# An encoder block on eight cores: weights loaded in 1 MB pieces of 8 KB runs, and routing and gate sums moved into the expert loop

### Which function is being tuned?

```python
ada = silu(c) @ w_ada + b_ada                    # shift1, scale1, gate1, shift2, scale2, gate2
h = rmsnorm(x, g1) * (1 + scale1) + shift1
q, k, v, hq, ff, fb, hi, hg, ga, gb = split(h @ w_in)
y = sigmoid(ga) * (attn(q, k, v) @ w_branch_attn) + sigmoid(gb) * (hgrn2(...) @ w_branch_hgrn)
x = x + gate1 * (y @ w_out)
h2 = rmsnorm(x, g2) * (1 + scale2) + shift2
# PEER: 8 heads, 2 x 128 keys each, 16 experts a head and token
s1, s2 = (h2 @ peer_wq) scored against keys1, keys2
top 16 of s1, top 16 of s2, top 16 of their 256 sums -> expert index e, g = softmax(scores)
out = sum over the 128 experts of gelu(h2 . u[e]) * g * v[e]
x = x + gate2 * out
return rmsnorm(x, final_norm_g)
```

### What was edited?

- `PER` goes from 2 to 1. Each load is one place: 1 MB, in 8 KB runs, with its own semaphore. The host layout follows. The ring keeps its ten places.
- `EARLY` is gone. The ring's last load is the last piece of `w_query`, and all four `w_gate` blocks are issued by POOL behind the gathers and multiplied after pair 31.
- `route(1)` and `gates(1)` stand in DVE's pair loop ahead of the dot of pair 4, that is behind the fourth. ACT's `choice_exps(1)` moves behind the second Gelu.
- The half sums of the gate (and the spreading of the final norm's gain) become `spread_and_half`, in PE's pair loop ahead of pair 8, that is behind the eighth. ACT copies the gain behind the fifth Gelu.

```diff
-PER = 2
+PER = 1
-BLOCKS, FIRST, EARLY = 8, 4, 1
+BLOCKS, FIRST = 8, 4
+SPREAD_AT = TOPK // 2
...
-        for b in range(EARLY):
-            for m in range(0, HALVES, PER):
-                gate_at += stream("pe_used", a["w_gate"][b][:, m:m + PER, :, :])
...
-            for b in range(EARLY, BLOCKS - FIRST):
-                n = PAIRS + b - EARLY
+            for b in range(BLOCKS - FIRST):
+                n = PAIRS + b
                 buffer_free(n)
...
-            choice_exps(1)
-            act.wait_ge(S("fg_spread"), 1)
-            act.activation(fgq[:, :], ps[6][:, :], ACT.Copy).then_inc(S("fg_kept"), 1)
             for g in range(groups):
+                if g == 2:
+                    choice_exps(1)
+                if g == SPREAD_AT // GROUP + 1:
+                    act.wait_ge(S("fg_spread"), 1)
+                    act.activation(fgq[:, :], ps[6][:, :], ACT.Copy).then_inc(S("fg_kept"), 1)
...
-            def early_gates():
-
-                pe.wait_ge(S("h2rep_ready"), 4)
+            def spread_and_half():
+
                 pe.wait_ge(S("x1q_ready"), 1)
                 pe.wait_ge(S("consts_made"), CONSTS_MADE + 2)
                 pe.matmul(ps[6][:, :], sel[:, :], quarter[:, 1, :], start=True, stop=True).then_inc(S("fg_spread"), 1)
+                pe.wait_ge(S("cs_spread"), 1)
                 pe.wait_ge(S("ada_used"), 3 * KT + KT // 2)
                 at = slice(0, COLS * FIRST)
                 for g in range(NG):
                     pe.matmul(ps[1][OWN * g:OWN * g + OWN, at], sel[:, OWN * g:OWN * g + OWN], quarter[:, 0, at],
                               start=True, stop=False, tile_position=(0, OWN * g))
+                for g in range(NG):
                     mm = pe.matmul(ps[1][OWN * g:OWN * g + OWN, at], ones[:, 0:OWN], acc[:, GATE2 % 2, W // 2 * g:W // 2 * g + W // 2],
                                    start=False, stop=True, tile_position=(0, OWN * g))
                 mm.then_inc(S("gate_done"), 1)
-                pe.wait_ge(S("cs_spread"), 1)
-
-                for b in range(EARLY):
-                    for m in range(HALVES):
-                        c = gate_at[HALVES * b + m]
-                        landed(pe, c)
-                        gate_half(b, m, ring[:, c % RING, :, :].rearrange("p a n -> p (a n)")).then_inc(S("pe_used"), 1)
...
-            early_gates()
+            pe.wait_ge(S("h2rep_ready"), 4)
             pe.wait_ge(S("own_read"), N_OWN)
             for pair in range(PAIRS):
+                if pair == SPREAD_AT:
+                    spread_and_half()
                 if pair % GROUP == 0:
                     pe.wait_ge(S("fa_ready"), pair // GROUP + 1)
...
             route(0)
             gates(0)
-            route(1)
-            gates(1)
             dve.wait_ge(S("h2rep_ready"), 4)
...
             for pair_n in range(PAIRS):
+                if pair_n == 2 * GROUP:
+                    route(1)
+                    gates(1)
                 gathered(dve, pair_n)
```

More of the change, by code:

```diff
@@ L280, in stream @@
             return [len(chunks) - PER + n for n in range(PER)]
-        ada_at, all_at, own_at, gate_at = {}, [], {}, []
+        ada_at, all_at, own_at = {}, [], {}
         next_ada = [0]
@@ L1062, in _ @@
             bank7_free(pe, "x2")
-            for b in range(EARLY, BLOCKS - FIRST):
+            for b in range(BLOCKS - FIRST):
                 for m in range(HALVES):
                     pe.wait_ge(S(f"gate_in{b}{m}"), 16)
-                    mm = gate_half(b, m, rows_of(PAIRS + b - EARLY, m))
+                    mm = gate_half(b, m, rows_of(PAIRS + b, m))
                 mm.then_inc(S("gate_done"), 1)
@@ L1437, in residual @@
             def residual(n, first, end):
-                dve.wait_ge(S("gate_done"), 1 + end - FIRST - EARLY)
+                dve.wait_ge(S("gate_done"), 1 + end - FIRST)
                 at = slice(COLS * first, COLS * end)
```

### What does the profiler show before the change?

The page is one execution under the profiler, slowest core; times in us unless marked ns, Lnnn a source line. Parts: engine busy times, 40 slices in busy tenths (PEclk is TensorE's granted clock), DMA queues, the critical chain, the costliest instruction groups (busy, mean ns, idle before and its releaser), DMA issues.

```text
span 973.6 us, 7533 instructions; the slowest of 8 cores (964.5 to 973.6 us)
## 1 busy us (share of the span) xinstructions
PE 637.1 (65%) x3188; PEld 258.0 (27%) x3188; DVE 284.5 (29%) x391; ACT 105.6 (11%) x192; POOL 56.9 (6%) x60
## 2 busy tenths in 40 slices
PE   1574579678978797779778897674677522222226
PEld 0031133223433333334333263231233200000004
DVE  1002042354244316342440220000203634343432
ACT  0110020001110001001022332100112100000001
POOL 2000000000000000000000000000002122222210
PEclk9787588889979798889879989767567555555556
DMA  9999999999999999999999999999999999999994
GB/s 279 338 335 334 337 342 326 335 337 337 331 341 329 342 341 332 336 342 341 329 339 339 339 341 337 340 337 342 335 340 332 351 323 343 342 343 342 340 336 157
DMA packets 22940, 322.78 MB, mean 332 GB/s; under 512 B 2549, under 2 KB 2678, under 8 KB 2810
## 3 DMA queue, kind: packets, MB, share of 16 engines
q1 hardware_dynamic: 17144, 246.70, 75.1%
q0 software_dynamic: 5472, 73.40, 22.0%
q10 hardware_dynamic: 290, 2.20, 0.8%
HBM read 322.03 MB, written 0.26 MB: 331 GB/s over the span
## 4 chain that ended last, share of the span: by engine, by line
DMA 68%; PE 25%; DVE 4%; issue 1%; ACT 1%; SPq 0%; POOL 0%; DVEq 0%
DMA ring<-uv_dram,eidx 15%; DMA ring<-w_ada_dram 14%; PE ps L691 12%; DMA ring<-w_query_dram 6%; DMA ring<-w_k_dram 5%; DMA ring<-w_i_dram 5%; DMA ring<-w_gb_dram 5%; PE ps L705 4%; DMA ring<-w_brb_dram 3%; DMA ring<-w_out_dram 3%; DMA ring<-w_maj_dram 3%; DMA ring<-w_min_dram 3%; DMA ring<-w_half_dram 3%; DMA ring<-w_v_dram 2%; PE ps L1058 2%; DVE acc L1104 2%
## 5 line engine op out<-in xcount | busy, mean ns | idle before, releaser
L691 PE MATMUL ps<-ring,hT 128*128 128x512 f32 x576 | 284.3, 656 | 79.5 <-DMA ring<-w_i_dram 18.4
L691 PEld LDWEIGHTS ps<-ring,hT 128*128 128x128 f32 x576 | 119.9, 212 | 238.7 <-issue 150.6
L1104 DVE SCALAR_TENSOR_TENSOR acc<-ring,cs,acc 128x2048 f32<-128x2048 f32 x45 | 105.8, 2351 | 130.0 <-DMA ring<-w_ada_dram 127.0
L1058 PE MATMUL ps<-ring,fa 128*32 128x512 f32 x208 | 47.1, 1042 | 86.7 <-DVE fa L1422 86.7
L1428 DVE CUSTOM_DVE_ANT_0 ring<-ring,h2rep 128x2048 f32<-128x2048 f32 x26 | 59.7, 2295 | 88.1 <-DMA ring<-uv_dram,eidx 88.1
L753 PE MATMUL ps<-ring,csb 128*32 128x512 f32 x256 | 50.9, 939 | 46.6 <-DMA ring<-w_ada_dram 46.5
L705 PE MATMUL ps<-ring,hT 128*32 128x512 f32 x448 | 58.9, 653 | 9.3 <-DMA ring<-w_gb_dram 9.3
L431 POOL DMA_INDIRECT ring<-uv_dram,eidx x26 | 39.7, 1528 | 103.1 <-PE ps L1058 78.2
L721 PEld LDWEIGHTS ps<-consts,ps_sb 128*128 128x128 f32 x224 | 33.9, 231 | 27.6 <-issue 27.5
L1058 PEld LDWEIGHTS ps<-ring,fa 128*32 128x32 f32 x208 | 8.3, 161 | 123.8 <-DVE fa L1422 103.4
L1058 PE MATMUL ps<-rows,fa 128*32 128x512 f32 x48 | 10.9, 1001 | 45.3 <-DVE fa L1422 44.5
(11 more groups left out here) (271 smaller groups left out, 382.8 us busy)
## 6 DMA issues: line engine op xcount, KB each, us to landing
ring<-w_ada_dram SPq DMA_DIRECT2D x40, 2048.0 KB, 25.3
ring<-w_ga_dram SPq DMA_DIRECT2D x8, 2048.0 KB, 21.4
ring<-w_gb_dram SPq DMA_DIRECT2D x8, 2048.0 KB, 23.2
ring<-w_out_dram SPq DMA_DIRECT2D x8, 2048.0 KB, 29.7
ring<-w_query_dram SPq DMA_DIRECT2D x8, 2048.0 KB, 27.2
ring<-w_k_dram SPq DMA_DIRECT2D x4, 2048.0 KB, 26.4
ring<-w_q_dram SPq DMA_DIRECT2D x4, 2048.0 KB, 21.5
ring<-w_v_dram SPq DMA_DIRECT2D x4, 2048.0 KB, 24.8
```

Source lines behind the costliest of these rows:

```text
L691: mm = pe.matmul(ps[t][:, :], hT[:, 4 * j + k, P * t:P * t + P], ring[:, c % RING, k, :], start=(j == 0 and k == 0), stop=(j == 3 and k == 3))
L1058: mm = pe.matmul(ps[2][OWN * g:OWN * g + OWN, :], fa[:, (pair // GROUP) % 2, pair % GROUP, :], rows_of(pair, 1)[:, W * g:W * g + W], start ...
L1104: ins = dve.scalar_tensor_tensor(d, w, cs[:, k:k + 1], d, ALU.mult, ALU.add)
```

### What were the times without the change?

| | |
|---|---|
| median of 3 runs | 975.16 us (971.61 to 976.07) |
| the profiled execution, its own time | 975.27 us |
| its span, slowest core (core 4) | 973.6 us |
| spans of the eight cores | 964.5 to 973.6 us |
| PE busy | 637.1 us (65%) |
| DVE busy | 284.5 us (29%) |
| moved by DMA on core 4 | 322.78 MB, mean 332 GB/s |
| granted TensorE clock, mean of core 4 | 0.769 |

### What was predicted before the run?

The prediction took memory shared by each pair of cores as the bound. Its terms were all 0 but -0.7 us for PE's early block: 975.27 + 0 - 0.7 = 974.6 us, range 966 to 982.

### Did it help?

New time over old: 0.9924, so faster.

| | before | after |
|---|---|---|
| median | 975.05 us (970.71 to 982.31, 9 runs) | 967.84 us (965.57 to 969.05, 9 runs) |
| ratio, 95% interval | | 0.9924 [0.9898, 0.9949] |
| spans of the eight cores | 964.5 to 973.6 us | 962.6 to 966.8 us |

The changed kernel is 7.2 us faster, 0.76%. That is more than the 0.5% which the prediction set for "same", and the interval doesn't touch 1. The time is inside the range of the prediction; the likeliest case, "same", did not come, and rival C's time (966) is the nearer one.

The account below looks back on a forecast made before the run.

Parts of the forecast that it names:

- "same": Outcome class for the whole kernel: 970.3 to 980.0 us, not told from no change; chance 0.48.
- rival C: Weight loads: shorter runs read faster, or the finer ring shortens the loop; 974.6 - 8.7 = 966 us, chance 0.28.
- Bytes: Whole kernel: none added or removed, the gate's 2.1 MB moves from SP's queue to POOL's; 0 us.
- Half the run length, twice the loads: SP's weight loads: memory's rate for 8 KB runs taken as unchanged; 0 us, bounds +7.3 to -8.7.
- No gate block ahead of the gathers: Switch from weights to gathers: less load cover while DVE routes, but 6.5 us remain; 0 us.
- rival D: Switch to gathers runs dry: gathers flow only after the weights end; 6.5 us gap, 981 us, chance 0.08.
- PE's early block out of the way: Gathers: the seventh is issued earlier, ending the shortage at 772 to 780 us; saves 0.7 us (0.2 to 1.3).
- Second routing: DVE's pair loop, behind the fourth dot: pair 4's dot up to 8.4 us later, unnoticed by DMA; 0 us.
- half sums: PE's pair loop, behind the eighth pair: hold PE 9.9 us, next group about 1.1 us late; 0 us.
- The tail: After the last gather: four gate blocks follow instead of three, PE keeps up; 0 us, +3.3 if exposed.

Follow-up runs that it names:

- the first trace: The unchanged kernel before, in the profiled execution that the prediction was read from; 975.27 us.
- light before: The kernel before with 15 of every 16 products of the second token tile left out in the weights for all tokens; 963.43 us, ratio 0.9887.
- light after: The changed kernel with 15 of every 16 products of the second token tile left out in the weights for all tokens; 966.29 us, ratio 0.9922.
- experiment 6: The changed kernel with the first gate block again ahead of the gathers: 966.23 us; then also with the last 66 chunks in 2 MB loads: 964.42 us.
- the change's second trace: The changed kernel run again, unchanged, beside the kernel before on the same chip; 966.01 us, ratio 0.9904.
- the moves alone: The changed kernel with `PER = 2`, so 2 MB loads in 16 KB runs and the rest of the change kept; 975.47 us, ratio 1.0006.
- second and third trace of before: The kernel before run again twice, unchanged; 973.24 us, ratio 0.9976, and 973.04 us, ratio 1.0011.
- `PER = 1` only: The kernel before with 1 MB loads in 8 KB runs, all else unmoved, gate block still ahead of the gathers; 966.60 us, ratio 0.9911.
- gate block kept: The changed kernel with the first gate block again the ring's last load, multiplied ahead of pair 0; 966.23 us, ratio 0.9919.
- mixed: The changed kernel with the first gate block ahead of the gathers and the last 66 chunks in 2 MB loads; 964.42 us, ratio 0.9898.

### Why was the prediction wrong in its likeliest case?

**Bytes**: held, 322.79 MB against 322.78.

**Half the run length, twice the loads: predicted 0 in a range of +7.3 to -8.7 us; it was nearly all of the 7.2 us gained.** This is the step that failed. The sum treated the change of `PER` as a question of how fast memory serves 8 KB pieces, and bounded that with the gate blocks at the end. The answer to that question is about 0 (8 KB runs in 2 MB loads: 0.9988), and 1 MB loads in 8 KB runs are if anything the slower ones where nothing starves (339.6 to 340.5 in 500 to 700 us, against 340.4 to 342.5 for 2 MB loads in 16 KB runs, and 338.9 in the first trace). What counted was the ring. I named it in half a sentence of rival C and dismissed it with "share 1.00 leaves no gap that a finer ring could fill". So C came true by its second half, and not by the first, the order of addresses, on which I had put most of its argument. Its size, -8.7, was right by coincidence: it was derived from addresses. That the measured time lies in the range is luck for the same reason, as only this bound took the range down to 966.

Why the trace misled: its share of 1.00 belonged to an execution with a granted clock of 0.86 in the heavy stretch. I read it as a property of the kernel and did not ask how much PE could slow down before the ring ran dry, although PE was busy 160 of 200 us there and the chain gave it 25%. At 0.87 PE had 20% of slack; at 0.79 it is 12% on the mean of the stretch (174 to 177 us of work in 200), and in its dense groups none.

What stays open: in that first trace the weights came at 337.5 GB/s in 100 to 500 *without* holes, and at 338.9 in 500 to 700, where the other two traces have 341.9 and 340.4; its gathers came at 339 to 343 (800 to 920 us), theirs at 341 to 347. Its time, 975.27, is near theirs, so that execution lost by a lower rate throughout what the others lost in holes. No run here explains the lower rate, nor shows that the 9 timed runs behind the ratio lost their time in holes rather than so. That `PER = 1` gained as much in the later runs, beside traces of before that do show the holes and a clock that is the usual one, speaks for it.

**More loads, and smaller ones.** The fixed cost for each DMA that the Trainium skill states (DMA: Bandwidth & Descriptors, Anatomy of one DMA; its figure there is fitted to DMAs that the general engine issues, and these loads are SP's) again didn't add up in line: 115 more loads, and a share of 1.00 in 100 to 700 [kernel after]. The Trainium skill's rule that larger DMAs fill bandwidth better (Perfetto Trace Analysis, DMA Optimizations) agrees with light before against light after (343.5 and 340.4) and with experiment 6, and not with the change as a whole: bandwidth while a load flows was worth under 1%, and the time in which no load could be issued was worth more.

**No gate block ahead of the gathers: predicted 0, with 6.5 us of cover; the cover was about 0.** The trace of the kernel before could have told it. I counted 8 whole chunks, 8.39 MB, behind the last landed chunk of the first half. SP's queue on core 4 in 719.1 to 780 us and in 737.4 to 780 us:

```profile
q1 hardware_dynamic: 559, 8.01, 39.7%
```

```profile
q1 hardware_dynamic: 146, 2.02, 13.7%
```

8.01 MB came, not 10.5 (8.39 and the gate's 2.1): loads that are issued together arrive together, so those behind the last landed one were partly here. When the first gather was issued 2.02 MB were left, about as much as the gate block holds. After the change 5.64 MB came on core 0 from 713 on (here 713 to 770), 16.6 us at 340 GB/s, and the first gather went out 16.5 us behind that core's 713.1:

```profile
q1 hardware_dynamic: 782, 5.64, 28.9%
```

So rival D's mechanism was there, on the cores that came late to routing. Its price was 2.1 us of shortage on core 0 and (340 - 325) x 20 / 340 = 0.9 us on the mean (0.5 us in the change's second trace, with 331 GB/s), not 6.5, since the first gather starts on time and only the tail of the weights is thin.

**PE's early block out of the way: predicted -0.7 (0.2 to 1.3).** The shortage at 770 to 800 vanished as said. Its cause was misread: the late gather is the sixth, not the seventh, and it waited for the slot in which the gate block lay, not for the first pairs' products (kernel after, and experiment 6). The seventh, which does need them, went out at 757 on core 0 and at 756.2 on core 4, before the 760 to 765 forecast, but only since the first gather was earlier too (729.7 and 725.5, not 737.4): it follows that one by 27 and 31 us, where the forecast had 23 to 28. From 329 to 345.5 GB/s on the mean it is 1.4 us against the first trace, and from 341, 0.4 us against the other two. The moves together came out at 1.0006. In the change's traces what this term gained and what the missing cover lost are each about 1 us or less. With the moves alone the cover was hardly missed (341 GB/s in 720 to 740 against 344 and 345 in the second and third trace of before), so that the one cancels the other is not shown; the times only say that their sum is within 0.3%.

**Second routing, half sums**: 0, held. `route(1)` starts at 765.7 on core 1 and ends at 773.8, pair 4's dot follows at 774.1, and the cores move 342 to 353 GB/s through it. The half sums stand behind pair 7's products at 794.0 to 796.9 on core 1, 3 us where I had allowed 9.9. They didn't wait before either: PE had no idle time between them. What the prediction overlooked is their order. Before, a product of `quarter` and one of `acc` alternate in each quarter of PE's columns; after, the four quarters' products stand side by side (the two loops of the diff). Core 4 before and core 2 after, both at a granted clock of 0.50:

```profile
754.62 1.06 PE L1016 MATMUL ps<-quarter,sel 4*32 4x256 f32 x2
755.61 1.06 PE L1018 MATMUL ps<-acc,ones 128*32 128x256 f32 x2
```

```profile
795.04 1.08 PE L1016 MATMUL ps<-quarter,sel 4*32 4x256 f32 x8
796.04 1.08 PE L1019 MATMUL ps<-acc,ones 128*32 128x256 f32 x8
```

Four quarters (x8) now take the time that one took (x2). In every kernel with the old order it is 1.05 or 1.06 us for each two on all eight cores, in every kernel with the new one 0.63 to 1.08 us for eight.

**The tail**: 0, held. From the end of the last gate half's products to the end of the span it is 966.8 - 962.0 = 4.8 us on core 1, before 973.6 - 968.5 = 5.1 on core 4. The 7.4 us that the prediction named began in the middle of that half; that was a misreading of a row with 75 of its instructions.

### What carries over to other kernels?

Before a ring is called bound by memory because its DMA share is 1.00, work out how busy the engine that frees its places would be at the lower granted clocks of other executions, and hold its longest group against what is really in flight; one profile shows one clock. A load that fills several places is seen by its user only when the last byte is there, so choose its size by stage: small where compute runs close to the DMA rate, large in long runs where it doesn't. And to know the cover that is left in a queue, count the bytes that still come after that moment, not the loads that have not landed.

### What did the runs show of the hardware that I had not expected?

- The granted clock of the same program in the same stretch (100 to 500 us, mean of eight cores) was 0.86, 0.78 and 0.79 in three executions of the kernel before. It was 0.84 in four traces of 1 MB loads with the changed order of use (the change twice, `PER = 1` only, gate block kept) and 0.89 in a fifth (mixed), but 0.78 and 0.79 in the two kernels of 1 MB loads that keep the order in pairs. The order of work alone may move the clock; that was not tried by itself.
- Weights in 1 MB loads of 8 KB runs come at 339.4 to 340.2 GB/s a core over 20 to 720 us in seven traces, and don't go above it when PE's work is taken away. 2 MB loads of 16 KB runs reach 340.4 to 343.5 where nothing starves (but 337.5 and 338.9 in the first trace), and 2 MB loads of 8 KB runs 338.6 in 500 to 700. What one core of a pair leaves, its neighbour takes: with gate block kept, core 0 moves 400 GB/s in 770 to 780 while core 1 moves 277.
- At the thin end of a queue a load lands late: the last piece of `w_query` on core 0 after the change came 36.1 us after its issue (median 28.9), though SP's queue moved only 0.12 MB in 733 to 743, beside 3.1 MB of gathers. PE waited 7.84 us for that last piece.
